# Half of the output projection placed beside the last rounds of a recurrence, and two feed-forward groups merged

## The edit

Half c=0 of the output projection is cut into pieces of six matmuls, `(t, j)`: token tile t with a quarter j of the input rows; j = 0, 1 are rows of the dilated attention, j = 2, 3 of the recurrence. The pieces are issued in rounds 9, 10 and 11, between the steps of `chain`, `norm` and `late`, by the table `PIECES`; the splits of `MA` and `MR` that they need, now by token tile, follow the table `SPLITS`. `MA` is loaded back in eight parts, each behind an earlier mark of the recurrence; two of the four weight blocks of the half are prepared ahead, and two in round 9 in places of their own. Gate, bonus and normalisation of the last chunk take other buffers and steps, and `MX` and `X2` lie elsewhere. After round 11 only half c=1 is left. At the end, `down` of groups 14 and 15 is one pass that adds four weight blocks in PSUM, with one addition to `FO` in place of two; the last tile is squared, scaled, added and stored by halves.

```diff
+SPLITS = {9: (((0, 1), (1, 1), (2, 1)), ("w0", (3, 1)), ((4, 1), (5, 1)), ((6, 1), "w1"), ((7, 1),), (), ()),
+          10: (((0, 0), (1, 0)), ((2, 0),), ((3, 0),), ((4, 0),), ((5, 0),), (), ((6, 0),)),
+          11: (((7, 0),), (), (), ())}
+
+PIECES = {9: ((), ((0, 0),), ((0, 1), (1, 0)), ((1, 1),), ((2, 0),), ((2, 1), (3, 0)), ((3, 1),)),
+          10: (((4, 0), (4, 1)), ((0, 2), (0, 3)), ((1, 2), (1, 3)), ((2, 2), (2, 3)), ((3, 2), (3, 3)), ((4, 2), (4, 3)), ()),
+          11: (((5, 0), (5, 1), (5, 2), (5, 3)), ((6, 0), (6, 1), (6, 2), (6, 3)), ((7, 0), (7, 1), (7, 2), (7, 3)), ())}
...
             for j in range(4):
-                W.block(a["w_out_2"][0], 512 * c, 512, k0=2 * j, K=2, **(two if c == 0 and j < N_EARLY else {}))
+                W.block(a["w_out_2"][0], 512 * c, 512, k0=2 * j, K=2, **(dict(raws=2, place=j - N_EARLY) if c == 0 and j >= N_EARLY else two if c == 0 else {}))
...
-            for c in range(2):
-                us = W.take4(pe, ("mixout", c))
-                for t in range(8):
-                    pe_tokens(pe, ("mixout", c, t), 512, t, us, [m_lo[t // 2, 0], m_lo[t // 2, 1]], t == 7, out_act["mixout", c, t])
-                    if c == 1:
-                        mix_line()
+            us = W.take4(pe, ("mixout", 1))
+            for t in range(8):
+                pe_tokens(pe, ("mixout", 1, t), 512, t, us, [], t == 7, out_act["mixout", 1, t])
+                mix_line()
             mix_line()
             wait_all(pe, [t_lo["h3", t, 4] for t in range(4)])
...
-            down(14)
+
             allb.ids, allb.i = list(range(6)), -1
-            down(15)
+            ws = [W.take(pe, ("down", 15, i)) for i in range(4)]
+            for t in range(8):
+                for c in range(2):
+                    key = ("down", 15, t, c)
+                    b = bank[key] = allb.next()
+                    wait_all(pe, free[b])
+                    for i, (u, wh, wl) in enumerate(ws):
+                        g, j = 14 + i // 2, i % 2
+                        wait_all(pe, [u_lo[g, j, t // 4], w_lo[u]])
+                        ub = ubuf[(2 * g + j) % 4]
+                        uh, ul = ub[:, 128 * t:128 * t + 128], ub[:, 1024 + 128 * t:1152 + 128 * t]
+                        pe.mm(Bk[b], uh, wh[:, 0, 512 * c:512 * c + 512], i == 0, False)
+                        pe.mm(Bk[b], uh, wl[:, 0, 512 * c:512 * c + 512], False, False)
+                        m = pe.mm(Bk[b], ul, wh[:, 0, 512 * c:512 * c + 512], False, i == 3)
+                    m.then_inc(*mm_done(*key))
+                    free[b] = [out_dve[key]]
...
+            def gate(t, b):
+                wait_all(pe, free[b] + [load["gate_up"], xg_done["xg"]])
+                pe.mm(Bk[b], XG[0:96, 128 * t:128 * t + 128], UPS[0:96, :], True, True).then_inc(*mm_done("gate_up", t))
+                free[b] = [gn_dve["out", t]]
+
             def norm(t):
+                if t == 7:
+                    gate(t, 5)
                 yield from (None,) * 7
...
+            us = []
+
+            def piece(t, j):
+
+                key = ("mixout", 0, t)
+                u, wh, wl = us[j]
+                if j == 0:
+                    bank[key] = (0, 1, 2, 3, 7)[t] if t < 5 else t - 5
+                    wait_all(pe, free[bank[key]])
+                b = bank[key]
+                wait_all(pe, [w_lo[u], m_lo[t, 1 if j < 2 else 0]])
+                tok = slice(128 * t, 128 * t + 128)
+                for k in range(2):
+                    pe.mm(Bk[b], AH[:, 2 * j + k, tok], wh[:, k, :], j + k == 0, False)
+                    pe.mm(Bk[b], AH[:, 2 * j + k, tok], wl[:, k, :], False, False)
+                    m = pe.mm(Bk[b], AL[:, 2 * j + k, tok], wh[:, k, :], False, j + k == 4)
+                if j == 3:
+                    m.then_inc(*mm_done(*key))
+                    free[b] = [out_act[key]]
+                elif t == 7:
+                    m.then_inc(*w_used(u))
+                if t == 7:
+                    W.done(u, (mm_done, key) if j == 3 else (w_used, u))
+
+            def early(r):
+                if r == 9:
+                    W.extra_place = [(pr_pe, ("tok", 7, 1)), (pr_pe, ("ab", 7))]
+                    us.extend(W.take(pe, "mixout") for j in range(2))
+                    for k in range(2):
+                        W.pump(("mixw", k))
+                    us.extend(W.take(pe, "mixout") for j in range(2))
+                for step in PIECES[r]:
+                    for t, j in step:
+                        piece(t, j)
+                    if r == 11 and step and step[0][0] > 5:
+                        W.may_grow = True
+                        over = [(ch_pe, ("y", 7)), (gn_dve, ("out", 7)), (tr_act, ("mr", 7, 0)), (pr_act, ("Q", 7))]
+                        W.extra, W.extra_raw = {i: over for i in range(2, 6)}, {2: over}
+                        W.pump(("mixout", 0, step[0][0]), times=2)
+                    yield
+
+            chunks(first, second, chain, norm, late, early)
+            allb.ids, allb.i = list(range(6)), 2
...
-            for j in range(4):
-                c2 = slice(256 * j, 256 * j + 256)
-                for i, (lo, src) in enumerate(((4, MR), (0, MA))):
-                    if i:
-                        act.wait_ge(*load["mixa"])
-                    else:
-                        wait_all(act, [tr_act["mr", t, 0] for t in range(8)])
-                    act.act(AH[:, lo:lo + 4, c2], src[:, :, c2], ACT.Copy).then_inc(*m_hi(j, i))
-                for k in range(2):
-                    W.hi(act, ("mix", j, k))
...
+            def split(t, i):
+
+                tok = slice(128 * t, 128 * t + 128)
+                if i:
+                    wait_all(act, [load["mixa", t], pr_pe["PQ", 7], ch_pe["y", 6]])
+                else:
+                    wait_all(act, [tr_act["mr", t, 0], ch_pe["y", 7], gn_dve["bonus", 6], gn_dve["bonus", 7]])
+                act.act(AH[:, 4 - 4 * i:8 - 4 * i, tok], (MA if i else MR)[:, :, tok], ACT.Copy).then_inc(*m_hi(t, i))
+
+            def out(t):
+                wait_all(act, [mm_done["mixout", 0, t]] + ([m_lo[k, 1] for k in range(8)] if t > 3 else []))
+                act.act(MX[t][:, 0:512], Bk[at("mixout", 0, t)], ACT.Copy).then_inc(*out_act("mixout", 0, t))
+
+            def early(r):
+                pieces_ = PIECES[r]
+                for n, step in enumerate(SPLITS[r]):
+                    for x in step:
+                        if x in ("w0", "w1"):
+                            W.hi(act, ("mixw", int(x[1])))
+                        else:
+                            split(*x)
+                    if n and r > 9 and pieces_[n - 1] and pieces_[n - 1][-1][1] == 3:
+                        out(pieces_[n - 1][0][0])
+                    if r == 11 and n in (2, 3):
+                        W.hi(act, ("mixout", 0, n + 4))
+                    yield
+
+            chunks(first, second, chain, norm, late, early)
...
+            def scaled_half(c):
+
+                dve.wait_ge(*out_dve["down", 15, 7, c])
+                dve.tt(relu_buf[c], FO[:, 7, 512 * c:512 * c + 512], MASK[:, 512 * c:512 * c + 512], ALU.mult).then_inc(*scaled("ffn", 7, c))
...
             up(15)
-            down(14)
-            down(15, finish)
+            for i in range(4):
+                W.lo(dve, ("down", 15, i))
+            ss = stat("ffn7", 2)
+            for t in range(8):
+                for c in range(2):
+                    dst = FO[:, t, 512 * c:512 * c + 512]
+                    wait_all(dve, [mm_done["down", 15, t, c], out_dve["down", 13, t, c]])
+                    dve.tt(dst, Bk[at("down", 15, t, c)], dst, ALU.add).then_inc(*out_dve("down", 15, t, c))
+                    if t and not c:
+                        finish(t - 1)
+                    if t == 7:
+                        scaled_half(c)
+                        if not c:
+                            dve.wait_ge(*ms_sum["ffn", 7, 0])
+                            dve.ts(ss[:, 0:1], ss[:, 0:1], 1.0 / D, ALU.mult, EPS, ALU.add).then_inc(*ms_mean("ffn", 7))
+            dve.wait_ge(*ms_root["ffn", 7])
+            dve.recip(ss[:, 1:2], ss[:, 1:2]).then_inc(*ms_inv("ffn", 7))
+            wait_all(dve, [ms_inv["ffn", 7], load["x2", 7]])
+            for c in range(2):
+                dve.wait_ge(*scaled["ffn", 7, c])
+                x = X3[7][:, 512 * c:512 * c + 512]
+                dve.stt(x, relu_buf[c], ss[:, 1:2], x, ALU.mult, ALU.add).then_inc(*added_last("ffn", c))
 
         def dve_streams(dve):
...
+            def split(t, i):
+
+                tok = slice(128 * t, 128 * t + 128)
+                at_ = (slice(None), slice(4 - 4 * i, 8 - 4 * i), tok)
+                dve.wait_ge(*m_hi[t, i])
+                dve.tt(AL[at_], (MA if i else MR)[:, :, tok], AH[at_].bitcast(F32), ALU.subtract).then_inc(*m_lo(t, i))
+
+            def early(r):
+                for n, step in enumerate(SPLITS[r]):
+                    for x in step:
+                        if x in ("w0", "w1"):
```

(153 more changed lines are left out.)

51 lines of the change are left out of this document (17 added, 34 removed).

## What the kernel has to compute

```python
def second_block(x, ...):
    h = _rms_norm(x, norm_mix_pre[i])
    z = h @ w_in_first
    q, k, v = z[..., 0:512], z[..., 512:1024], z[..., 1024:1536]
    ...
    attn = _rms_norm(_dilated_attention(q, k, v), attn_out_gain[i])   # (1, 1024, 512)
    rw = _rwkv7(r_r, k_r, v_r, xw, xa, xg, ...)                       # (1, 1024, 512), a scan over tokens
    mixed = jnp.concatenate([attn, rw], axis=-1) @ w_out[i]           # 1024 x 1024 weights
    x = x + _rms_norm(mixed, norm_mix_post[i])
    h = _rms_norm(x, norm_ffn_pre[i])
    f = jnp.square(jax.nn.relu(h @ w_ffn_up[i])) @ w_ffn_down[i]      # 1024 -> 4096 -> 1024
    return x + _rms_norm(f, norm_ffn_post[i])
```

## Baseline

| what | value |
|---|---|
| median of 3 runs | 2600.78 us (2599.45 to 2601.22) |
| profiled execution, its own time | 2593.12 us |
| its span in the trace | 2591.3 us |
| mean granted TensorE clock | 0.969 |
| TensorE busy | 2433.9 us, 94% of the span |
| VectorE busy | 1041.6 us, 40% |
| ScalarE busy | 803.8 us, 31% |
| GpSimd busy | 279.0 us, 11% |
| chain that ended last | PE 84%, DVE 6%, ACT 4%, issue 3%, DMA 2% |

### One profiled run, no edit

How to read it: one execution, slowest core, us unless ns; L and a number is a source line. 1 busy time by engine, 2 the same in 40 slices (tenths; PEclk the granted TensorE clock), 3 DMA queues, 4 the chain that set the end, 5 groups by cost and what they waited for, 6 DMA issues and landing times.

```text
span 2591.3 us, 40153 instructions
## 1 busy us (share of the span) xinstructions
PE 2433.9 (94%) x17336; PEld 1920.6 (74%) x17336; DVE 1041.6 (40%) x1819; ACT 803.8 (31%) x1477; POOL 279.0 (11%) x307
## 2 busy tenths in 40 slices
PE   7899989999999999998999988988899999999997
PEld 6776768987566467785688878866778888888885
DVE  6224542221142226205624534653733434343436
ACT  4124442222332214215524524423522121212121
POOL 1200011120101110000000011220311010101013
PEclk9999999999999999999989989988999999999998
DMA  4110111213002333200011120004311111111103
GB/s 158 33 53 27 52 50 65 70 57 133 0 1 78 126 106 98 79 9 1 1 48 61 39 85 4 4 36 159 116 34 53 45 50 48 49 49 49 49 25 130
DMA packets 108736, 151.10 MB, mean 58 GB/s; under 512 B 13680, under 2 KB 70128, under 8 KB 108304
## 3 DMA queue, kind: packets, MB, share of 16 engines
q1 hardware_dynamic: 101120, 121.27, 14.7%
q0 software_dynamic: 7440, 27.27, 2.7%
HBM read 121.25 MB, written 27.26 MB: 57 GB/s over the span
## 4 chain that ended last, share of the span: by engine, by line
PE 84%; DVE 6%; ACT 4%; issue 3%; DMA 2%; POOL 1%; SPq 0%; DVEq 0%; ACTq 0%; POOLq 0%
PE PS L101 79%; PE PS L104 5%; DVE R L71 2%; DVE W L63 1%; DVE Wr L63 1%; ACT Wr L97 1%; POOL A L63 1%; ACT W L97 1%; DMA RAWS<-w_in 1%; DVE Ar L63 0%; ACT C L97 0%; ACT PS L98 0%; ACT R L97 0%; DMA C<-c_invf 0%; DVE A L63 0%
## 5 line engine op out<-in xcount | busy, mean ns | idle before, releaser
L101 PE MATMUL PS<-Wr,Ar 128*128 128x512 f32 (+2 forms) x3072 | 714.4, 389 | 12.8 <-DVE Ar L63 5.7
L101 PEld LDWEIGHTS PS<-Wr,Ar 128*128 128x128 f32 x3072 | 566.4, 191 | 131.9 <-ACT C L97 9.5
L101 PE MATMUL PS<-Ar,Wr 128*128 128x512 f32 (+1 forms) x2592 | 608.2, 396 | 3.6 <-DVE Ar L63 3.6
L101 PEld LDWEIGHTS PS<-Ar,Wr 128*128 128x128 f32 (+1 forms) x2592 | 492.8, 191 | 109.5 <-DVE Ar L63 4.0
L101 PE MATMUL PS<-Wr,Rr 128*128 128x512 f32 x1536 | 350.6, 389 | 0.0
L63 DVE TENSOR_TENSOR Wr<-RAWS,Wr 128x1024 fp32r<-128x1024 f32 (+2 forms) x150 | 179.3, 1204 | 416.9 <-ACT Wr L97 415.2
L101 PEld LDWEIGHTS PS<-Wr,Rr 128*128 128x128 f32 x1536 | 288.4, 188 | 59.8
L97 ACT ACTIVATE Wr<-RAWS 128x1024 fp32r<-128x1024 f32 (+2 forms) x150 | 154.2, 1038 | 409.1 <-PE PS L101 347.3
L63 DVE TENSOR_TENSOR R<-PS,R 128x512 f32<-128x512 f32 x256 | 171.1, 687 | 128.0 <-PE PS L101 128.0
L97 ACT ACTIVATE R<-PS 128x512 f32<-128x512 f32 (+3 forms) x128 | 70.1, 556 | 412.3 <-PE PS L101 231.3
L101 PE MATMUL PS<-W,R 128*64 128x128 f32 (+2 forms) x1088 | 168.9, 344 | 6.3 <-DVE W L82 5.1
(11 more groups left out here) (128 smaller groups left out, 1969.3 us busy)
## 6 DMA issues: line engine op xcount, KB each, us to landing
RAWS<-w_in SPq DMA_DIRECT2D x36, 512.0 KB, 4.5
RAWS<-w_ffn_up SPq DMA_DIRECT2D x32, 512.0 KB, 4.0
RAWS<-w_ffn_down SPq DMA_DIRECT2D x32, 512.0 KB, 3.5
RAWS<-w_in_first SPq DMA_DIRECT2D x25, 512.0 KB, 4.1
weights_kept<-C POOLq DMA_DIRECT2D x32, 256.0 KB, 2.3
RAWS<-w_out SPq DMA_DIRECT2D x16, 512.0 KB, 5.8
C<-weights_kept SPq DMA_DIRECT2D x32, 256.0 KB, 2.6
x_kept<-R POOLq DMA_DIRECT2D x16, 512.0 KB, 2.9
```

The lines of the kernel that those rows point to most:

```text
L101: return self.e.matmul(out, l, r, start=start, stop=stop) if self.e else self.none
```

## Forecast, written ahead of the run

In rounds 9 to 11 a serial chain was taken to bound the kernel, leaving TensorE waiting; overlap there gains 29 us and the end 8, so 37 us off 2600.78 gives 2564 us, range 2554 to 2579.

## On the chip

Run time went down by 0.75%.

The changed kernel takes 2579.6 us (median, 2574.85 to 2582.07) against 2600.29 us: a ratio of 0.9925, 95% interval 0.9911 to 0.9938. It is 20.7 us faster, a little over half of the forecast 37 us, and 0.6 us above the top of the forecast range; small against the whole kernel, but clear of the noise. The profiled execution took 2574.85 us, with a span of 2573.1 us against 2591.3.

A forecast was written before the change was run, and what follows sets the result against it.

The forecast's parts named there:

- forecast 37 us: Whole kernel: 29 us from the projection beside the rounds plus 8 us at the end, off 2600.78 us.
- the forecast range: Whole kernel time: between 2554 and 2579 us, with 2564 us expected; faster given 0.94.
- Overlap with the rounds: Rounds 9 to 11: c=0's 43.7 us of matmuls fit beside 14.8 us of old work; perfect packing takes 58.5 us.
- The 6 us: Round 9 to end of c=0: added for in-order engines, splits queued with the recurrence and c=1's weights, giving 1785.4.
- Where c=0 ended before: Projection in the old kernel: eight tiles take 46.2 us from 1768.04, so c=0 ends at about 1814.3; gain about 29 us.
- Half c=1, its norms and loads stay: Second half of the output projection: stays as it was, with no gain or cost counted.
- The feared other side: Rounds and c=1: stretched recurrence chain, waits for weights and x eat both gains, ending near 2606 us; slower 0.03.
- The end: Last `down` and tile: VectorE keeps up, trailing some 4.5 us, not 11.9; smaller last store perhaps 1 us; gain about 8.

## Review

### Why the prediction was right on the overlap and the end, and wrong on half c=1

The main cause of the measured 20.7 us (2600.29 to 2579.6 us): half c=0 of the output projection runs in time that TensorE spent waiting for the recurrence, which takes 21.9 us out of the stretch from the start of round 9 to the end of c=0 (88.3 to 66.4 us), and the merged end takes 9.2 us out of the tail (18.9 to 9.7 us); 8.5 us of this are given back in half c=1, mostly because ScalarE waits 11.07 us there for a feed-forward weight whose load had been queued behind 4 MB of x, so that TensorE stands 4.57 us for the norms of the first tile. That the time came out only 0.6 us above the range hides two wrong readings of 8.5 and 5.1 us.

- **Overlap with the rounds: right.** The forecast was that the 43.7 us of matmuls fit beside the rounds, with the clock kept up, and that the stretch from round 9 to the end of c=0 takes 64.5 us (58.5 if packed without gaps, and 6 for order and splits). It took 66.4, of which TensorE was busy 61.1 us and idle 5.3 us. The 6 us were an allowance with no row under it; that it came so close is partly luck. With the same matmuls placed behind the rounds, and all else as in the change, the stretch took 88.5 us and the kernel 2600.7 us, so the gain comes from the overlap and not from weights that stand ready. The granted clock was 1.00 from 1740 to 1760 us with the pieces, and 0.50 before; how much of the gain is the clock's, no run separates. The Trainium skill, "TensorE: Matmul & The Clock Gate", section "What's actually happening", says that the clock follows how busy TensorE has been and has two levels, 1.2 and 2.4 GHz; the trace agrees, with TensorE busy 17.1 of these 20 us with the pieces and 10.9 before.
- **Where c=0 ended before: wrong by 5.1 us.** The forecast counted nine tiles from 1768.04 to 1820.07 us and so put the end of c=0 at 1814.3. ScalarE's copies show 1809.2: the copy at 1814.64 us is already that of the first tile of c=1, and 1820.07 the end of the second. The two rows of the chain hold 140 and 89 matmuls, 229 together and more than the 216 of nine tiles; TensorE had begun at 1763.28. The stretch before was 88.3 us long, not 93.4, and the gain in it 21.9 us, not 29.
- **"Half c=1, its norms and loads stay": the step that failed.** The forecast put the cost in c=1 at nothing; it was 8.5 us. No work was added to c=1, but what had been hidden behind c=0 lost its cover. Before, x was loaded during c=0's matmuls (from 1778.56 us), and ScalarE had its weight splits behind it, the one for the feed-forward at 1811.88 us, when the first tile of c=1 was finished (1814.64). In the changed kernel the loads of x start only at 1789.86 us, 1.9 us ahead of the end of c=0, the load of that weight behind them, and ScalarE works in order: its copy of the first tile of c=1 stands behind a split that waits 11.07 us for its load. The Trainium skill, "TensorE: Matmul & The Clock Gate", section "Architectural detail: the array is 16× 32×32, not 1× 128×128", says that ScalarE's queue is a strict first-in, first-out one; the trace agrees, the finished tile was copied 0.96 us after that split began. TensorE, which had not waited there, then waits 4.57 us to turn the first tile. The stretch from the end of c=0 to the feed-forward run grew from 75.8 to 84.3 us. Moving the splits of the first two feed-forward weights behind three tiles brought it to 79.5 us, loading the weight ahead of x to 77.9 us, and in both TensorE's wait of 4.57 us is gone. The rest, 2 to 4 us, is open in part: 0.9 and 1.6 us of it are a wait for the last weight blocks of c=1 (next point); the splits themselves (1.05 us on ScalarE and 1.2 us on VectorE for each weight) now lie inside the line of norms, which is argued and not shown to be what is left.
- **The feared other side: half right.** The forecast named waits for the weights of c=1 and for tiles of x as what could eat the gain. TensorE did wait for the last weight blocks of c=1, but little: with the splits moved, its first tile came 6.3 us behind the last of c=0 in place of 5.44, with the load moved 7.0. The long wait was for a weight of the stage after, and x made it late without being waited for itself: with the split out of the way GpSimd took its first tile of x without a wait for its load.
- **The end: right.** Forecast 8 us, measured 9.2: 7.2 because VectorE ends 4.7 us behind TensorE and not 11.9 (4.5 was forecast), and 2.1 at the last store, where 1 was forecast. With the end alone in the kernel before, the tail fell by the same 9.2 us and the time by 11.2 us (interval 6 to 14), so it does not depend on the new place of the projection.
- **The sum.** Forecast 29 + 8 = 37 us. By the stretches 21.9 + 9.2 - 8.5 = 22.6 us, and 20.7 us by the median. Of the 14.4 us between forecast and stretches, 8.5 were given back in c=1, 5.1 were never there, 1.9 went into a longer overlap, and the end gave 1.2 more than forecast; rounding makes up the rest.

### What to carry to other kernels

When a block of work is moved earlier, list what was hidden behind it (loads, splits of later weights) and give each a new place, or it stands in front of the next stage. Put preparations for a later stage behind the copies that the present stage waits for in an in-order queue, and issue the load that is waited for first ahead of bulk loads that have slack. To read where a half ends, count the copies out of PSUM by engine: rows merged by line cross the border between halves.

### What was not expected of the hardware

A queue of ready work pays back part of a late start: a first square 9.0 us later, counted from the end of c=0, cost only 5.7 us at the eighth square and 4.8 us at the start of the feed-forward run, since the tiles finished in the meantime followed at 3.1 to 5.6 us in place of 5.44 to 5.9, and from the fourth on both lines ran at some 6.5 us a tile. And the same 192 matmuls of the last pass took 43.68 us in every kernel here, with two or with four weight blocks added up in a bank.
